# Keeping the last group of expert gates on chip, with other buffers and orders around it

**Profile.** One profiled execution on the slowest core, in us unless ns is written; L12 is line 12 of the kernel. 1 busy time (PEld: TensorE's weight loads), 2 busy tenths in 40 slices (PEclk: granted clock), 3 DMA queues, 4 the chain that ended last, 5 costly groups with the idle time before them and its releaser, 6 DMA issues. The chain is left out here.

```text
span 3046.0 us, 42251 instructions
## 1 busy us (share of the span) xinstructions
PE 2901.8 (95%) x14433; PEld 2442.9 (80%) x14433; DVE 1802.6 (59%) x2998; ACT 1119.9 (37%) x2318; POOL 1828.8 (60%) x1154
## 2 busy tenths in 40 slices
PE   6989999999999899999999989999999999999998
PEld 5757899999999777777777668888778887788886
DVE  7764178967466588888873452222367887422226
ACT  2232215556564244444443432220235552322103
POOL 5525687777899555565534136666566674466674
PEclk9999999999999999999999999999999999999999
DMA  8412254555899999999952013222222111222231
GB/s 314 157 69 83 92 161 142 197 195 189 291 338 348 365 375 411 401 409 404 410 203 83 28 51 108 97 96 100 80 90 67 59 63 53 81 98 95 101 103 69
DMA packets 168332, 538.97 MB, mean 177 GB/s; under 512 B 16160, under 2 KB 73632, under 8 KB 151712
## 3 DMA queue, kind: packets, MB, share of 16 engines
q1 hardware_dynamic: 82544, 301.62, 28.1%
q0 software_dynamic: 18432, 134.23, 11.0%
q10 hardware_dynamic: 67248, 101.86, 9.2%
HBM read 485.21 MB, written 52.43 MB: 177 GB/s over the span
## 5 line engine op out<-in xcount | busy, mean ns | idle before, releaser
L2545 POOL TENSOR_TENSOR wlo<-ring,whi 128x1024 fp32r<-128x1024 f32 x384 | 976.5, 2543 | 32.1
L2543 POOL TENSOR_SCALAR whi<-ring 128x1024 fp32r<-128x1024 f32 x384 | 425.6, 1108 | 918.8 <-issue 438.5
L563 PE MATMUL ps<-norm_hi,whi 128*128 128x384 f32 (+1 forms) x1288 | 461.6, 358 | 18.9 <-ACT A L1418 10.3
L564 PE MATMUL ps<-norm_lo,whi 128*128 128x384 f32 (+1 forms) x1288 | 447.9, 348 | 0.0
L565 PE MATMUL ps<-norm_hi,wlo 128*128 128x384 f32 (+1 forms) x1288 | 447.6, 348 | 0.0
L563 PE MATMUL ps<-whi,mixed_hi 128*128 128x512 f32 x768 | 304.1, 396 | 26.3 <-DVE wlo L2137 24.0
L2569 POOL TENSOR_TENSOR wlo<-ring,whi 128x512 fp32r<-128x512 f32 x126 | 173.7, 1379 | 232.0 <-ACT whi L1522 232.0
L565 PE MATMUL ps<-whi,mixed_lo 128*128 128x512 f32 x768 | 302.2, 393 | 0.0
L564 PE MATMUL ps<-wlo,mixed_hi 128*128 128x512 f32 x768 | 302.0, 393 | 0.0
L563 PE MATMUL ps<-mix_hi,whi 128*128 128x512 f32 x744 | 290.9, 391 | 0.0
L565 PE MATMUL ps<-mix_hi,wlo 128*128 128x512 f32 x744 | 289.7, 389 | 0.0
(11 more groups left out here) (364 smaller groups left out, 5855.9 us busy)
## 6 DMA issues: line engine op xcount, KB each, us to landing
ring<-stream SPq DMA_DIRECT2D x519, 512.0 KB, 3.4
gelu_map<-A ACTq DMA_DIRECT2D x128, 192.0 KB, 3.4
gate_map<-A ACTq DMA_DIRECT2D x48, 512.0 KB, 5.0
A<-gelu_map ACTq DMA_DIRECT2D x128, 192.0 KB, 10.9
A<-gate_map ACTq DMA_DIRECT2D x31, 768.0 KB, 14.1
A<-ada_w SPq DMA_DIRECT2D x10, 2048.0 KB, 7.9
A<-ada_w SPq DMA_DIRECT2D x4, 1024.0 KB, 22.7
X<-x_in SPq DMA_DIRECT2D x1, 2048.0 KB, 19.0
```

The source lines that it names most:

```text
L563: first = mm(out_, lh, rh, start=start, stop=False)
L564: mm(out_, lh, rl, start=False, stop=False)
L2543: g.tensor_scalar(h[:], raw[:], 1.0, 0.0, ALU.mult, ALU.add).then_inc(whi_ready, 1)
L2545: g.tensor_tensor(rest[:], raw[:], h[:].bitcast(F32), ALU.subtract).then_inc(split_ready, 1)
```

**Timings so far.**

| | before |
|---|---|
| time, median of 3 runs | 3048.24 us |
| the profiled execution's own time, its span | 3047.7 us, 3046.0 us |
| busy: TensorE, VectorE, GpSimd, ScalarE | 2901.8, 1802.6, 1828.8, 1119.9 us |
| up products, first operand pair (L563, 1288 with the `norm_hi` of other stages) | 461.6 us busy, 18.9 us idle before |
| down products, first operand pair (L563, 768) | 304.1 us busy, 26.3 us idle before |
| gather of expert rows (GpSimd, 128) | 1328 ns each |
| DMA of a gate group (`A<-gate_map`, 31, 768 KB) | 14.1 us from issue to landing |
| DMA of a gelu tile (`A<-gelu_map`, 128, 192 KB) | 10.9 us from issue to landing |
| store of gates (`gate_map<-A`, 48, 512 KB) | 5.0 us from issue to landing |
| ScalarE's idle time before the gelu at 1004.78 us, ended by the DMA of a gelu store | 11.59 us |
| moved by DMA, in slices from up's second half into down | 291 to 411 GB/s |

**Computes.**

```python
def peer_layer(h, w_query, peer_keys1, peer_keys2, peer_u, peer_v):
    ...
    sc, ci = lax.top_k(cand, PEER_TOPK)
    ...
    idx = e1 * N_KEYS + e2
    gates = jax.nn.softmax(sc, axis=-1).astype(h.dtype)
    ...
    def chunk_fn(args):
        hx, ix, gx = args
        u = peer_u[ix]
        a = jax.nn.gelu(jnp.einsum('td,thkd->thk', hx, u), approximate=False)
        vsel = peer_v[ix]
        return jnp.einsum('thk,thkd->td', gx * a, vsel)
```

**Modification.**

- The last 64 of the 384 dense tokens' gates stay in SBUF (planes 32 to 47). Their eight stores of 512 KB fall away, and a gate group is loaded with five parts in place of six. `mix` becomes two instructions per step, 320 and 64 columns wide, in place of one of 384.
- Three gate groups are held in place of two and are loaded eight steps ahead in place of four; gelu tiles are loaded seven steps ahead in place of four.
- The gelu output has three places in place of two.
- In up, all products with the high part of a tile come first, and those with the low part last; the first 16 of 24 wait for the high part alone.
- Gathered rows have eight buffers in place of nine. Of these five can be used when down begins (nine before); the other three lie over the kept gates and come free after 32, 64 and 96 steps of mixing.
- The first two mixed tiles are split ahead of the last gelu; the split mixed tiles lie over up's operand. Down starts with other banks of PSUM and asks for the last gelu's bank only at its third pair of products.
- The twelve VectorE instructions of the rope angles, after step 8 in one piece, are dealt out one to every fourth step; the sines come at step 60 in place of 16.

```diff
...
 DN = P * len(DENSE)
+LOADED = 2 * len(DENSE) - 1
+GATE_RING = 3
 PIECES = 8
 HOT_RING = 8
+GELUS = 3
...
-ROW_PLANES = (48, 54, 58, 0, 4, 8, 12, 40, 44)
+ROW_PLANES = (48, 54, 58, 8, 12, 32, 36, 40)
+ROWS_LATE = 5
...
+    free = [last_slot(3) + 1, last_slot(3) + 2, last_slot(3) + 3] + [down + 1] * (ROWS_LATE - 3)
+    free += [down + KEPT_PER_BUFFER * (k + 1) - 3 for k in range(ROWS - ROWS_LATE)]
...
-    order = [3, 4, 5, 6, 7, 8, 0, 1, 2]
     for k in range(left):
         dot = max(down + 7 + (NKEY - 10) * k // left, rows[-1][2] + 1)
-        b = order[k % ROWS]
+        b = min(range(ROWS), key=lambda a: free[a])
...
-PARTS_AT = dict(mixed=(36, 32), norm1=(0, 8), mix=(0, 8), norm2=(0, 8), x_mla=(0, 8),
+PARTS_AT = dict(mixed=(4, 0), norm1=(0, 8), mix=(0, 8), norm2=(0, 8), x_mla=(0, 8),
...
-        gate_ring = A[:, GR:GR + 8, :].rearrange("p (h x) t -> p h (x t)", h=2)[:, :, 0:4 * DN]\
-            .rearrange("p h (b n) -> p h b n", b=2 * len(DENSE))
+        gate_ring = A[:, GR:GR + 8, :].rearrange("p a t -> p (a t)")[:, 0:GATE_RING * LOADED * 256]\
+            .rearrange("p (h b n) -> p h b n", h=GATE_RING, b=LOADED)
...
-        gelu_out_ = accf[:, 4352:4352 + 2 * DN].rearrange("p (s t) -> p s t", s=2)
+        hot2 = [at.rearrange("p (s i) -> p s i", s=4) for at in (accf[:, 4480:4480 + T], plane(53))]
+        tokens = accf[:, 3456:3456 + D]
+        gelu_out_ = accf[:, 2304:2304 + 3 * DN].rearrange("p (s t) -> p s t", s=GELUS)
...
-        DOWN_BANKS, TURNED_BANKS = (0, 2, 6), (2, 3, 0, 1, 4, 5, 6, 7)
+        DOWN_BANKS, TURNED_BANKS = (2, 6, 0), (2, 3, 0, 1, 4, 5, 6, 7)
         SUM_PLANES = (62, 24, 26, 28)
-        POS_AT, ROPE_AT, SIN_AT = 2, 8, 16
+        POS_AT, ROPE_AT, ROPE_STEPS, ROPE_EVERY, SIN_AT = 2, 8, 12, 4, 60
...
-            def up_step(t, i, s, k):
+            def up_high(t, i, s, k):
 
                 p = PROD["up"] + t + s
                 if k == 0:
-                    tile_in(FIRST["up"] + t + s, i * 2)
+                    high_in(FIRST["up"] + t + s, i * 2)
                     pe.wait_ge(bank_free, i * 2 + p + 1)
-                wh, wl = (x[(FIRST["up"] + t + s) % SPLIT][:, k, :] for x in (whi, wlo))
-                begun, last = three(ps[:, p % 2, 0:DN], (wh, wl), (hi("norm2", k)[:, dense], lo("norm2", k)[:, dense]),
-                                    k == 0, k == KC - 1)
+                out_, wh = ps[:, p % 2, 0:DN], whi[(FIRST["up"] + t + s) % SPLIT][:, k, :]
+                begun = mm(out_, wh, hi("norm2", k)[:, dense], start=k == 0, stop=False)
+                mm(out_, wh, lo("norm2", k)[:, dense], start=False, stop=False)
                 if k == 0:
                     begun.then_inc(tiles_started, 1)
+
+            def up_low(t, i, s, k):
+
+                p = PROD["up"] + t + s
+                if k == 0:
+                    low_in(FIRST["up"] + t + s, i * 2)
+                wl = wlo[(FIRST["up"] + t + s) % SPLIT][:, k, :]
+                last = mm(ps[:, p % 2, 0:DN], wl, hi("norm2", k)[:, dense], start=False, stop=k == KC - 1)
                 if k == KC - 1:
...
+            def gate_products(phase, i, s):
+
+                pe.wait_ge(hot2_ready, i * 2 + phase * AMONG + s + 1)
+                pe.wait_ge(gate_bank_free, i * 2 + phase * AMONG + s + 1)
+                pe.wait_ge(onehot_ready, i * 8 + phase * P + s * 4 + 4)
+                for at in range(4):
+                    last = mm(ps_gates[:, s, at, :], hot2[s][:, at, :], hot1[:, s * 4 + at, :], start=True, stop=True)
+                last.then_inc(onehot_free, 4)
 
...
 
-            pe.wait_ge(bank_free, 2 + PROD["up"] + NKEY)
             pe.wait_ge(gate_bank_free, 2 + DN // 4)
             pe.wait_ge(route_taken, len(DENSE))
 
@@ -906,6 +934,8 @@
                     wh, wl = tile_in(t, i * 4)
                     pe.wait_ge(mixed_lo, i * 4 + n + 1)
                     for b, bank in enumerate(DOWN_BANKS):
+                        if n == 0 and bank == 0:
+                            pe.wait_ge(bank_free, 2 + PROD["up"] + NKEY)
                         for half in range(2):
                             d = slice(4 * half, 4 * half + 4)
                             begun, last = three(ps[:, bank + half, :],
@@ -1409,20 +1439,16 @@
                 for tb in range(TB):
...
-            def gelu_one(n0, s, i=0, waits=True):
-
-                n, p = n0 + s, PROD["up"] + n0 + s
-                if waits:
-                    act.wait_ge(gelu_stored[s], i * 16 + 16 * (n // 2))
-                act.wait_ge(product_ready, i * 2 + p + 1)
+            def gelu_one(n):
+
+                p, s = PROD["up"] + n, n % GELUS
+                if n >= GELUS:
+                    act.wait_ge(gelu_stored[s], 16 * (n // GELUS))
+                act.wait_ge(product_ready, p + 1)
                 fn(gelu_out_[:, s, :], ps[:, p % 2, 0:DN], ACT.Gelu).then_inc(bank_free, 1)
-                act.wait_ge(bank_free, i * 2 + 2 + p + 1)
-                act.dma_start(gelu_map[bass.ds(i * 2 + n, 1)].rearrange("i j t -> j i t"),
+                act.wait_ge(bank_free, 2 + p + 1)
+                act.dma_start(gelu_map[n:n + 1].rearrange("i j t -> j i t"),
...
-            def load_gates(m, parts=2 * len(DENSE)):
-
-                act.dma_start(gate_ring[:, m // 4 % 2, 0:parts, :],
-                              gate_map[m // 4:m // 4 + 1, :, 0:parts, :].rearrange("g j b n -> (g j) b n"))\
-                    .then_inc(gates_loaded[m // 4 % 2], 16)
+            def load_gates(m):
+
+                act.dma_start(gate_ring[:, m // 4 % GATE_RING, :, :],
+                              gate_map[m // 4:m // 4 + 1, :, 0:LOADED, :].rearrange("g j b n -> (g j) b n"))\
+                    .then_inc(gates_loaded[m // 4 % GATE_RING], 16)
 
             def load_mixed(m):
 
-                act.wait_ge(gelu_stored[m % 2], 16 * (m // 2 + 1))
+                act.wait_ge(gelu_stored[m % GELUS], 16 * (m // GELUS + 1))
                 act.dma_start(A[:, UR + m % 8:UR + m % 8 + 1, 0:DN], gelu_map[m:m + 1].rearrange("i j t -> j i t"))\
                     .then_inc(ring_loaded[m % 8], 16)
             def high_mixed(n):
@@ -1507,11 +1534,11 @@
                 if n >= 4:
                     act.wait_ge(tiles_started, FIRST["down"] + n - 2)
                 fn(hi("mixed", n % 4)[:, 0:DN], A[:, UR + n % 8, 0:DN], ACT.Copy).then_inc(mixed_hi, 1)
-                if 4 <= n < NKEY - 4:
-                    act.wait_ge(mixed_lo, n - 3)
-                    load_mixed(n + 4)
-                    if n % 4 == 0:
-                        load_gates(n + 4)
+                if 1 <= n < NKEY - 7:
+                    act.wait_ge(mixed_lo, n)
+                    load_mixed(n + 7)
+                    if n % 4 == 0 and n >= 4 and n + 8 < NKEY:
+                        load_gates(n + 8)
...
             for k in range(TAIL):
-                gelu_one(done + k // 2 * 2, k % 2)
+                if k == TAIL - 1:
+                    act.wait_ge(product_ready, PROD["up"] + NKEY)
+                    for n in range(2):
+                        high_mixed(n)
+                gelu_one(done + k)
                 for n in rows_at(len(DENSE) * AMONG + k, DOT):
                     weigh(n)
                 if k < 4:
-                    for e in range(2 * k, 2 * k + 2):
-                        store_gates(len(DENSE) - 1, 1, e)
                     act.wait_ge(gate_stored[0], 128 * len(DENSE))
                     for s in range(2 * k, 2 * k + 2):
                         load_mixed(s)
                 if k == 2:
-                    load_gates(0, 2 * len(DENSE) - 1)
-                if k == 5:
                     for part in (1, 2):
-                        act.wait_ge(gate_stored[part], 64 * len(DENSE))
-                    load_gates(4)
-            for n in range(4):
+                        act.wait_ge(gate_stored[part], 64 * (len(DENSE) - 1))
+                    load_gates(0)
+                if k in (4, 5):
+                    load_gates(4 * (k - 3))
+            for n in range(2, 4):
                 high_mixed(n)
             for m in range(NKEY):
                 if m + 2 < NKEY:
...
-                dve.wait_ge(gates_loaded[n // 4 % 2], 16 * (n // 8 + 1))
+                dve.wait_ge(gates_loaded[n // 4 % GATE_RING], 16 * (n // (4 * GATE_RING) + 1))
                 a = A[:, UR + n % 8, 0:DN].rearrange("p (b t) -> p b t", b=2 * len(DENSE))
-                gate = gate_ring[:, n // 4 % 2, :, n % 4 * 64:n % 4 * 64 + 64]
-                if n >= 4:
-                    v.tensor_tensor(a, a, gate, ALU.mult).then_inc(mixed_ready, 1)
-                    return
-                dve.wait_ge(gate_bank_free, 2 + len(DENSE) * AMONG)
+                gate = gate_ring[:, n // 4 % GATE_RING, :, n % 4 * 64:n % 4 * 64 + 64]
+                if n == 0:
+                    dve.wait_ge(gate_bank_free, 2 + len(DENSE) * AMONG)
                 last = 2 * len(DENSE) - 1
                 v.tensor_tensor(a[:, 0:last, :], a[:, 0:last, :], gate[:, 0:last, :], ALU.mult)
```

(103 more changed lines are left out.)

**Effect.** Run time went down by 1.3%.

The kernel with the change takes 3010.13 us, the median of four runs (3005.57 to 3014.43), against 3047.56 us for the kernel before in the same comparison. The recorded ratio of the two is 0.9872 with a 95% interval of 0.9861 to 0.9883, some 1.3% less time (the medians alone give 0.9877). The profiled execution after took 3014.43 us, with a span of 3012.7 us.

What follows compares the result with a forecast made beforehand. The prediction took TensorE to bound the kernel in up and down, so its waits and slower clock could be won: 17 us in up plus 19 in down made 36, giving 3012 us, range 2998 to 3030.

Steps and rivals of the forecast that it cites:

- 17 us for up: Up and its end: waits for the gelu and for low weights, plus a slower clock, counted as 17 us won.
- 19 for down: Down: 19 us won, counted from TensorE's 24 us of waits for VectorE's half of the low weights and the clock.
- Three places and 4 MB fewer stores in that stretch should take most of it: Near up's end: most of 10.3 us of gelu waits go, 8.6 in one piece, laid to an earlier store's place.
- The 7.1 us of waits for low parts: In up: TensorE's 7.1 us of waits for the weights' low part should vanish, since those products come last.
- The wait for the first mixed tile: After up: this 2.3 us wait stays about as long, since the split must wait for up's last product.
- The 2 us counted for the clock at the end of up: Around up's long wait: the lower granted clock of 0.92 gives back perhaps 2 us.
- Loading gates eight steps ahead ... should end most of that: In down: earlier gate and gelu loads and dealt-out angles end most of VectorE's 26.2 us of holds by `mix`.
- the saved sixth: In down: DMA is full, at 406 GB/s, and a gate group shrinks only by a sixth, which holds the gain back.
- The rope angles: In down: the angles in one piece add to VectorE's holds; dealing them out helps; no size of its own.
- The feared loss: Down's first 32 steps: with five row buffers, dots wait 2 us each for gathered rows, 64 us, giving 3076; slower 0.05.
- The second piece of the mixing: In down: the second piece of `mix` adds up to 0.2 us a step on VectorE, holding the gain back.

**Why the forecast of 3012 us came true, and by which causes.**

The kernel got 37 us faster (3047.56 to 3010.13 us), and the main cause lies in up, the stage that multiplies the dense tokens with `peer_u`. It won 24.1 us, and two causes cover 22.5 of them: with the old order of products put back alone, high and low parts in turn, up took 12.0 us more, the largest single price; with the eight stores of the kept gates put back alone it took 10.5 us more. In down, the stage that mixes gelu and gates and multiplies them with `peer_v` in 128 steps, 15.0 us were won. There a sixth part of the gate loads put back cost up to 9.7 us, the rope angles in one piece 5.6, and gate loads four steps ahead in place of eight 3.6. These three add up to 18.9 us, more than the 15.0 won: each seems to be paid partly out of the same slack, so they can't be added. Two gelu places in place of three cost nothing that can be seen.

Each of these prices comes from one profile. Kernels that leave down as it is took 542.3 to 545.7 us there, so the price of the lead can hardly be told from scatter. By whole times, as ratios to the kernel before, the prices are some 15 us for the order, 7 for the stores, 6 for the sixth part, 2 for the angles and 3 for the lead, each uncertain by 6 to 8 us; only the first stands well clear.

**The sum was right, its parts were not.** The prediction counted 17 us for up and 19 for down; the profiles give 24.1 and 15.0. That 7 us too few and 4 too many nearly cancel, so that the time came out 2 us from the forecast, is in part luck.

**"Three places and 4 MB fewer stores in that stretch should take most of it": half right.** The waits for the gelu, 10.3 us, went. But with two places in place of three the kernel takes 3010.71 us, the same; with three places and the eight stores put back up is 10.5 us longer. The step that failed was the reason: I took the gelu to wait for its place, as the profile's releaser says. In fact ScalarE was held in its own DMA issues: 4.41, 5.95 and 1.29 us of them fill the 11.59 us of idle time, and with the stores put back 4.51, 5.95 and 1.47 us fill 11.93. Without the stores no gelu load took longer than 0.92 us to give out. A page of the Trainium skill, "DMA: Bandwidth & Descriptors", section "Issuing engines are not separate DMA queues", says the sequencer's time to start a DMA is usually small relative to the DMA itself. Here single issues took up to 5.29 us, for a load that landed 11.73 us after its issue began, so for a queue this full the measurement decides otherwise.

**The 7.1 us of waits for low parts: right mechanism, mis-sized.** They vanished, and 2.3 us for the high part came. But with the old order alone up took 12.0 us more, since the recorded waits of the products are an under-count: the weight loads of the first operand pair stood still 17.2 us in that run and 3.3 in the kernel after. The wait for the first mixed tile stayed about as long, as forecast (2.8 us, 2.3 before). The 2 us counted for the clock at the end of up were not separated; the granted clock from 960 us to the end of up was 0.97 in place of 0.92.

**"Loading gates eight steps ahead ... should end most of that": this step failed.** The prediction read TensorE's 24.0 us of waits in down as the price of late loads of gates and gelu and of the rope angles, and gave most of it to the longer leads. The waits fell to 11.4 us. The gate waits of VectorE did go (20.3 us to none), yet it then waited 11.7 us for gelu tiles; and with the gates loaded four steps ahead again its gate waits came back as 20.5 us while down took only 3.6 us more. So 20 us of waits for gates were worth some 1 to 4 us. DMA moved 405 GB/s or more in 33 of 40 slices of down (32 before), and loads given out earlier stood longer in the queue: the median gelu tile landed after 18.7 us in place of 11.5. Most tiles still landed further ahead of their use than before, but single ones stood up to 34.1 us and came late, so the wait moved from one load to the other. What cost more was work for DMA: with 128 KB per gate group put back, as loads of their own, down took 9.7 us more, though bytes and number of loads were not separated. I had named the saved sixth, but as a weak brake on the loss and not as a gain of its own.

**The rope angles were right, and under-weighted.** In one piece they hold VectorE for 7.5 us (1064.81 to 1072.28 us in the trace of before) and TensorE for 6.28, and the products after the wait run at 0.63 us in place of 0.39 for a while: 9.1 us lost between steps 10 and 16, where both kernels had taken 24.5 us for the six steps ahead. Put back alone they cost 8.8 us there and 5.6 us over down.

**The feared loss did not come.** With five row buffers in the first steps VectorE waited only 2.0 us for gathered rows in all of down. The second piece of the mixing cost 502 + 219 ns in place of 597, 0.12 us a step, and VectorE stayed busy 450 of 543 us.

What stays open: how the three parts in down share their slack, and whether the sixth part cost time by its bytes or by its loads. The gelu loads' longer lead, the third gate group, the fewer row buffers, the mixing in two pieces and the new start of down were not put back alone.

**What to carry to other kernels.**

Where DMA moves at one level in nearly all slices of a stage, a longer prefetch lead may only shift which load is late, as the gate loads' lead did here; count the bytes of the stage and divide by that rate before crediting a lead with the waits that it ends. Where the recorded gaps between products are shorter than the time that a change costs, read the idle time of the weight loads too. When an engine that also gives out DMAs stands idle, add up the lengths of its own issues in the gap before believing the releaser that the profile names. A burst of small instructions on the engine that feeds TensorE should be dealt out over the steps even if that engine has idle time on average.

**What the runs showed of the hardware.**

An issue of a gelu load on ScalarE's queue took 0.33 us as a rule, but up to 5.29 us behind gate stores of 512 KB with a DMA share of 0.98, and the issue of such a store up to 4.00 us; in the 11.59 us that five issues filled, ScalarE computed nothing. With one more gate load of 128 KB per group, gelu loads in down took up to 3.80 us to give out as well, without gate stores beside them.

The DMA of this one core levelled off at about 410 GB/s (405 to 415 in 33 of 40 slices of down in the kernel after) with loads and gathers of rows, at a share of 1.02 between 1140 and 1300 us. The Trainium skill's page "DMA: Bandwidth & Descriptors", section "Bandwidth", gives 425 GB/s for one load of 16 MB on a core alone. This mixed traffic stayed some 3.5% below.

A wait of TensorE can cost more than its length. Busy times and mean granted clock of two stretches of the kernel before, one right behind the 6.28 us wait and one behind a wait of 1.69 us (columns as above):

```profile
1075.00:1079.00 4.00, 3.66 (x9) 2.93 (x10) 4.00 (x7) 1.96 (x5) 1.48 (x1) 0.50 0.86 334
...
1253.00:1258.00 5.00, 4.76 (x21) 3.94 (x22) 3.41 (x6) 2.00 (x6) 2.70 (x2) 1.00 1.00 383
```

Behind the first the clock stood at half, 1.2 GHz, and 11 products ran at 0.63 us. Behind waits of 2.14 and 2.35 us it fell a little later, for eight products each, and so it did behind one of 1.81 us in the kernel after; behind those of 1.7 us, and one of 2.38 us in the kernel after, it did not. So the length of the wait alone does not tell whether the clock falls.
